# Search limits moved by three vector operations, and transposes placed behind the next unit's first chunk

## The diff under test

On VectorE the mantissa rounds move all limits of a group by three operations: the comparison of the counts with k (which also subtracts 0.5), its product with the steps, and the sum with the limits; a fourth halves the steps. Before, each limit was moved by an operation of its own, and all of these, the comparison and the halving wrote a sum through `accum_out`. The short operations are spread differently between the counts. On TensorE a unit's transposes are issued after the first chunk of the next unit, and the loop over units is written out.

```diff
@@ proj_pe
+    waiting = []
...
         for c in range(NCH):
             products(name, par, c)
+            if c == 0 and waiting:
+                turn(*waiting.pop())
         if name in TOKEN_MAJOR:
-            turn(name, j, par, u)
+            waiting.append((name, j, par, u))
...
     def after(name):
         if name == "q":
+            turn(*waiting.pop())
             pe.wait_ge(s.tev, 3 * (TMAJ_BEFORE["q"] + 4))
...
-    run_units(pe, unit, after)
+    for name, _, _, units in GROUPS:
+        for j in range(units):
+            u = FIRST[name] + j
+            unit(name, j, u % 2, u)
+        after(name)
@@ sel_memory
-    m.sel_p = sb("selection_sides", [P, NB - 1, 2])
-    m.sel_a = sb("selection_sums", [P, 2, 1])
-    m.sel_w = sb("selection_moves", [P, 2, 2])
+    m.sel_p = sb("selection_sides", [P, NB - 1])
@@ best_keys
-    def half_steps(g):
-        cn, sd, st = (part(x, g) for x in (count, side, step))
-        unused = m.sel_a[:, g, 0:1]
-
-        def move(q):
-            t = first[g] + q
-            return V.tensor_scalar(m.sel_w[:, g, :], side[:, t, :], step[:, t:t + 1], limit[:, t:t + 1],
-                                   ALU.mult, ALU.add, accum_out=limit[:, t:t + 1])
-        ops = [lambda: V.tensor_scalar(sd[:, :, 0], cn, float(k), 0.0, ALU.is_ge, ALU.add, accum_out=unused)]
-        ops += [lambda q=q: move(q) for q in range(n[g])]
-        ops += [lambda: V.tensor_scalar(st, st, 0.5, 0.0, ALU.mult, ALU.add, accum_out=unused)]
-        return in_turn(g, ops)
+    def half_steps(g, off=-0.5):
+        cn, sd, st, lim = (part(x, g) for x in (count, side, step, limit))
+        return in_turn(g, [lambda: V.tensor_scalar(sd, cn, float(k), off, ALU.is_ge, ALU.add),
+                           lambda: V.tensor_tensor(sd, sd, st, ALU.mult),
+                           lambda: V.tensor_tensor(lim, lim, sd, ALU.add),
+                           lambda: V.tensor_scalar(st, st, 0.5, None, ALU.mult)])
...
     def side_by_side(long, short):
-        per = -(-len(short) // len(long))
         for q, x in enumerate(long):
             x()
-            for y in short[q * per:(q + 1) * per]:
+            for y in short[q * len(short) // len(long):(q + 1) * len(short) // len(long)]:
                 y()
...
-    steps.done(V.memset(side[:, :, 1], -0.5))
     dve.sem_inc(exponents_done, 1)
-    rounds(MANTISSA_ROUNDS - 1, 2 * len(tiles) + 4, half_steps)
+    rounds(MANTISSA_ROUNDS - 1, len(tiles) + 2 * 4, half_steps)
...
-    steps.done(V.memset(side[:, :, 1], -1.0))
     for g in range(2):
         last[g] = steps.n
-        for x in half_steps(g)[:-1]:
+        for x in half_steps(g, -1.0)[:-1]:
             x()
```

## The computation

```python
h = rmsnorm(x, g_mix[l])
q, k, v, qi, ki, wi, u, gates = jnp.split(h @ w_in[l], PROJ_SPLITS, axis=-1)
...
dots = jnp.einsum('bthd,bsd->bths', q_idx, k_idx)
scores = jnp.einsum('bths,bth->bts', jax.nn.relu(dots), w_idx * (IDX_HEADS * IDX_DIM) ** -0.5)
_, idx = lax.top_k(jnp.where(causal, scores, NEG_BIG), k_top)   # k_top = 256
```

## Baseline

| | before |
|---|---|
| median of 3 runs | 2715.28 us (2709.78 to 2715.56) |
| the profiled execution, its own time | 2705.41 us |
| its span | 2703.5 us |
| TensorE busy, share of the span | 2496.0 us, 92% |
| VectorE busy | 1219.8 us, 45% |
| GpSimd busy | 878.7 us, 33% |
| chain that ended last: TensorE, VectorE | 72%, 11% of the span |

### One profiled run, no edit

The page is one execution under the profiler, slowest core; times in us unless marked ns, Lnnn a source line. Parts: engine busy times, 40 slices in busy tenths (PEclk is TensorE's granted clock), DMA queues, the critical chain, the costliest instruction groups (busy, mean ns, idle before and its releaser), DMA issues.

```text
span 2703.5 us, 40326 instructions
## 1 busy us (share of the span) xinstructions
PE 2496.0 (92%) x16075; PEld 2353.7 (87%) x16075; DVE 1219.8 (45%) x2847; ACT 615.2 (23%) x1081; POOL 878.7 (33%) x533
## 2 busy tenths in 40 slices
PE   7999999999999989999889337899999999999998
PEld 6999999999986789999655235799999999999996
DVE  4122222222254799999755553354522222222226
ACT  5211111111033332323355203212311111111102
POOL 2322222222233114999000350333442222222210
PEclk9999999999997999999898567999999999999999
DMA  4211111111012224553231210532031111111101
GB/s 126 63 47 48 48 47 47 48 47 48 16 51 94 71 71 152 179 167 116 112 125 63 65 18 3 192 106 79 1 93 48 48 47 47 48 47 48 32 1 63
DMA packets 183642, 187.36 MB, mean 69 GB/s; under 512 B 18613, under 2 KB 164265, under 8 KB 180890
## 3 DMA queue, kind: packets, MB, share of 16 engines
q1 hardware_dynamic: 163370, 131.05, 16.3%
q0 software_dynamic: 2944, 35.65, 3.6%
q10 hardware_dynamic: 17184, 18.54, 2.0%
HBM read 158.00 MB, written 25.78 MB: 68 GB/s over the span
## 4 chain that ended last, share of the span: by engine, by line
PE 72%; DVE 11%; issue 9%; POOL 4%; ACT 3%; SPq 0%; DMA 0%; DVEq 0%; ACTq 0%; POOLq 0%
PE ps L308 37%; PE ps L330 18%; PE ps L2040 3%; PE ps L2026 3%; PE ps L723 2%; DVE x_T L934 2%; PE ps L1043 1%; PE ps L806 1%; PE ps L1777 1%; DVE selection_moves L922 1%; PE ps L1031 1%; PE ps L78 1%; DVE x_T L1794 1%; ACT probs L1121 1%; PE ps L1056 1%
## 5 line engine op out<-in xcount | busy, mean ns | idle before, releaser
L308 PE MATMUL ps<-normed_split,f_weights_split 128*128 128x344 f32 x6336 | 1007.3, 320 | 0.6 <-DVE normed_split L2187 0.6
L308 PEld LDWEIGHTS ps<-normed_split,f_weights_split 128*128 128x128 f32 x6336 | 1000.9, 188 | 1.2 <-issue 1.0
L330 PE MATMUL ps<-f_hidden_split,f_down_split 128*128 128x344 f32 x3168 | 517.5, 322 | 1.4 <-DVE x_T L382 1.4
L330 PEld LDWEIGHTS ps<-f_hidden_split,f_down_split 128*128 128x128 f32 x3168 | 500.7, 188 | 10.5 <-DVE x_T L382 3.1
L368 DVE TENSOR_TENSOR scaled<-squares,ps 128x344 f32<-128x344 f32 x132 | 67.6, 512 | 839.1 <-PE ps L308 836.7
L268 POOL TENSOR_TENSOR f_hidden_split<-scaled,f_hidden_split 128x344 fp32r<-128x344 f32 x132 | 122.9, 931 | 970.2 <-DVE f_hidden_split L371 970.2
L723 PE MATMUL ps<-normed_split,in_weights_split 128*128 128x344 f32 (+1 forms) x2520 | 408.7, 323 | 11.8 <-POOL in_weights_split L698 7.9
L723 PEld LDWEIGHTS ps<-normed_split,in_weights_split 128*128 128x128 f32 (+1 forms) x2520 | 399.3, 188 | 18.2 <-issue 9.7
L382 DVE SCALAR_TENSOR_TENSOR x_T<-ps,x_T 128x344 f32<-128x344 f32 x528 | 272.4, 516 | 221.2 <-PE ps L330 221.1
L219 ACT ACTIVATE squares<-ps 128x344 f32<-128x344 f32 x132 | 60.2, 458 | 1078.1 <-PE ps L308 1078.0
L261 POOL TENSOR_TENSOR f_weights_split<-f_weights_raw,f_weights_split 128x1024 fp32r<-128x1024 f32 x86 | 204.6, 2400 | 45.5 <-ACT f_weights_split L211 45.5
(11 more groups left out here) (320 smaller groups left out, 2240.6 us busy)
## 6 DMA issues: line engine op xcount, KB each, us to landing
f_down_raw<-in_w_down SPq DMA_DIRECT2D x44, 512.0 KB, 3.5
f_weights_raw<-in_w_gate SPq DMA_DIRECT2D x43, 512.0 KB, 3.9
f_weights_raw<-in_w_up SPq DMA_DIRECT2D x43, 512.0 KB, 4.1
in_weights_raw<-in_w_in SPq DMA_DIRECT2D x34, 512.0 KB, 4.1
gates_T<-projected ACTq DMA_DIRECT2D x16, 516.0 KB, 4.4
gates<-gates_T SPq DMA_DIRECT2D x16, 516.0 KB, 4.6
x_meanwhile<-x_T SPq DMA_DIRECT2D x1, 4128.0 KB, 12.1
x_T<-x_meanwhile SPq DMA_DIRECT2D x1, 4128.0 KB, 20.1
```

The costliest lines, as they stand in the source:

```text
L308: mm = nc.tensor.matmul(m.ps[:, NCH * half + j % NCH, :CH], m.wh[:, 2 * (f % 2) + half, a, k * P:(k + 1) * P], m.xn[:, k, b, cols(c)], sta ...
L330: mm = nc.tensor.matmul(m.ps[:, 6 + n % 2, :CH], m.dh[:, slot, a, o * P:(o + 1) * P], m.hh[:, slot, b, cols(c)], start=(e == 0 and t == 0) ...
```

## Expected

The VectorE search, ending at 1311.4 us and releasing the attention stage, was taken as the bound. Stalls beside GpSimd would end it 100 us later, less perhaps 10, for 2805 us (2765 to 2845 at 8 in 10).

## Measured

Slower: a run takes 3.2% more time than it did.

The kernel became slower: 2802.7 us as the median, against 2715.42 us before, a ratio of 1.032 with a 95% interval of 1.0298 to 1.0342. One of the four executions after the change took 10366.94 us at a mean granted clock of 0.22 and is left out of the ratio; the other three took 2798.07 to 2804.12 us.

The account below looks back on a forecast made before the run.

Parts of the forecast that it names:

- The price: Halving rounds on VectorE: short operations stalling beside GpSimd make a round of eight take some 20 us, instead of 8.92.
- The undisturbed round: VectorE search: a halving round with eight short operations, all but two hidden between counts, takes about 7.6 us.
- The rule behind that price: Halving rounds: each GpSimd operation, 79 in 198 us, many of 4.6 us, lets about one short VectorE operation pass.
- The rest of the search: Tail of the VectorE search after the 22 halving rounds: 61 us, about 10 less without GpSimd beside it.
- the chain that isn't last: TensorE's products and gate store ending the projection stage, about 5 us of slack; hiding copy waits shortens it some 10 us.
- 1414 less 10: End of the VectorE search: near 1414 us, 100 us later; short GpSimd operations and idle gaps take perhaps 10 us off.

## Review

### Why the prediction was right

The main cause: the new short VectorE operations, which write no sum, wait until GpSimd's running instruction ends, and GpSimd is busy nine tenths of the halving rounds (a round is the seven counts and the moves of the limits between them). Beside GpSimd a round took 19.9 us instead of 8.92; 22 rounds took 303.0 us instead of 196.2, and the attention stage had to wait for them. With GpSimd's key work cut to an eighth and nothing else changed, the changed kernel took 2703.89 us, no longer slower than before (2710.55 us beside it). With the transposes alone moved it was 2704.6 us, with the new search alone 2807.08, so the loss is the search's.

- That new operations without a sum share something with GpSimd was read from a single exponent-round instruction of 1.93 us instead of 0.16 that ended with GpSimd's (the same trace has six such, each ending within 0.03 us of a GpSimd instruction). Right: with sums put back on the comparison and the halving alone, these two took 138 to 159 ns in every one of 53 cases beside GpSimd, while the two-tensor operations beside them still took 1.7 and 1.9 us in the median.
- The Trainium skill, "SBUF — State Buffer", section "Who interferes with whom", says that VectorE instructions with two SBUF inputs (beside a GpSimd instruction that reads SBUF), and `tensor_scalar` in its two-port mode but not in the form that writes its accumulator, contend with GpSimd for a port pair that the holder keeps for its whole instruction. The trace agrees: stalls of 4.78 and 3.88 us ended within 0.05 us of GpSimd's instruction, and operations with a sum never stalled.
- "VectorE: DVE Perf Modes" of the Trainium skill, section "What auto-detection actually checks", lets an odd length enter that mode where source and destination have equal lengths. The 128x3 halving, which stalled for 4.78 us, agrees.
- The price was sized by letting each of GpSimd's 79 instructions in 198 us pass one short operation, eight of which make a round: 20 us a round, and 11 rounds done when GpSimd ends near 1280 us. Measured: 19.9 us, and the twelfth round began at 1262.35 us. The undisturbed round was put at 7.6 us and took 7.37.
- The rule behind that price did not hold in general, so its close hit is in part luck. Of 80 short operations in ten rounds 30 did not wait and 50 waited some 2.5 us each; and with sums put back on half of them, where the rule gives about 10 us a round (four stalling operations, 80 GpSimd instructions in 197 us), a round took 15.2 us.
- The rest of the search, put at about 51 us without GpSimd beside it, took 45.1.
- It was said that the moved transposes shorten only the chain that isn't last. Wrong: the search itself starts behind TensorE's rows of q. With the transposes alone moved, the halving rounds began 7.3 us and the stage ended 5.3 us earlier. The VectorE instruction that waits for these rows, before and after the change:

```profile
947.86 1.06 DVE L1313 COPY k_index_T_high<-ps 8x512 f32<-8x512 f32 x1 [8.97 <-PE ps L1325]
...
939.54 1.06 DVE L1311 COPY k_index_T_high<-ps 8x512 f32<-8x512 f32 x1 [4.22 <-PE ps L1323]
```

- The search was to end at about 1404 us (1414 less 10) and ended at 1393.8. What came after the stage was taken as unchanged, but was 13.6 us longer in the profiled execution. The two misses pull in opposite ways, and that the total of 2802.7 us lies so close to 2805 is luck.

What stays open is the larger part of those 13.6 us. One stretch of TensorE work in the state space branch took 39.70 us at a mean granted clock of 0.55 of full speed, where it had taken 28.98 at 0.79: both begin at 0.50, the lower level of 1.2 GHz, after TensorE has waited 15.1 us for VectorE, and the rise to 2.4 GHz comes later after the change. It is not tied to TensorE's 97 us of standing still: with GpSimd's key work cut, where the stage ended at 1299.95 us, the same stretch took 40.15 us at 0.54, and with the transposes alone moved 25.85 at 0.91. The two other kernels with the new search took 38.17 us at 0.57 and 40.21 at 0.52; each of these figures is of a single execution. What sets the moment at which the clock rises there was not tried, and whether the change has a part in it stays open.

### What to carry to other kernels

Before exchanging VectorE instructions for fewer or shorter ones, look at what GpSimd does at that time, and at whether the old form wrote a sum: a sum that nobody reads can be what keeps an instruction from waiting. A stall shows as a longer busy time of the VectorE instruction, not as idle time, so compare min, median and max of one form in stretches with and without GpSimd. Where such waits are the limit, halving the number of operations that can wait need not halve the cost: with four instead of eight in a round, 41 of 52 waited instead of 50 of 80.

### What the runs showed of the hardware that was not expected

A waiting VectorE instruction can wait for two GpSimd instructions that follow each other. Timeline of both engines of the kernel after:

```profile
1187.94 7.17 DVE L927 TENSOR_TENSOR selection_bits<-selection_bits,selection_sides 128x3 f32<-128x3 f32 x1
1188.21 2.35 POOL L698 TENSOR_TENSOR in_weights_split<-in_weights_raw,in_weights_split 128x1024 fp32r<-128x1024 f32 x1
1190.51 4.57 POOL L1253 TENSOR_TENSOR x_T<-x_T 128x2048 f32<-128x2048 f32 x1
```

It ended at 1195.11 us, with the product (1195.08), and not with the split (1190.56). Two of the 63 stalls after the change were of this kind, both over a split and the product behind it.

GpSimd's 2048-wide products took 4.6 us before and after, so in the halving rounds it lost nothing to VectorE. It can wait as well: at the end of the search before, where VectorE works on wide tensors, a weight split of the usual 2.4 us took 3.45.

```profile
1279.32 1.49 DVE L1000 TENSOR_TENSOR_SCAN x_T<-x_T 128x640 f32<-128x640 f32 x1
...
1279.53 3.45 POOL L698 TENSOR_TENSOR in_weights_split<-in_weights_raw,in_weights_split 128x1024 fp32r<-128x1024 f32 x1
```
